# Sixteen slots in place of twelve for the value rows of six expert units, and a later load of one weight chunk

**Profile.** The page is one execution under the profiler, slowest core; times in us unless marked ns, Lnnn a source line. Parts: engine busy times, 40 slices in busy tenths (PEclk is TensorE's granted clock), DMA queues, the critical chain, the costliest instruction groups (busy, mean ns, idle before and its releaser), DMA issues.

```text
span 1628.7 us, 17534 instructions
## 1 busy us (share of the span) xinstructions
PE 1401.6 (86%) x6630; PEld 960.7 (59%) x6630; DVE 1020.6 (63%) x1845; ACT 534.8 (33%) x819; POOL 517.2 (32%) x553
## 2 busy tenths in 40 slices
PE   7999986977876777666776769999999999999998
PEld 6665655622322332222222337888999888699987
DVE  2245469555656655475753667677888466678864
ACT  3253320211111111110211315774444356354442
POOL 4000025567666766666666750000000000000000
PEclk9899998989879799889897999999999999999999
DMA  9323169899899999999999995424564554355642
GB/s 302 130 104 130 39 252 385 315 363 400 341 365 381 355 367 382 368 365 385 345 371 373 356 370 207 155 104 155 156 204 164 178 206 156 103 184 179 199 166 101
DMA packets 162723, 413.75 MB, mean 254 GB/s; under 512 B 11225, under 2 KB 57547, under 8 KB 162512
## 3 DMA queue, kind: packets, MB, share of 16 engines
q0 software_dynamic: 75632, 272.63, 44.3%
q1 hardware_dynamic: 86832, 139.94, 25.2%
q10 hardware_dynamic: 176, 0.07, 0.0%
HBM read 411.55 MB, written 1.05 MB: 253 GB/s over the span
## 4 chain that ended last, share of the span: by engine, by line
PE 59%; POOL 10%; issue 10%; DMA 8%; DVE 5%; another core or an unknown queue 4%; ACT 3%; DVEq 0%; SPq 0%; ACTq 0%
PE ps L1423 16%; PE ps L1268 11%; PE ps L1435 7%; PE ps L809 7%; POOL arena L3119 5%; PE ps L1156 3%; DMA arena<-in_peer_u,routes 2%; POOL ring L3130 2%; PE ps L1172 2%; PE ps L1139 2%; DMA wX<-in_peer_v,routes 2%; DVE arena L2665 1%; POOL mixed L3130 1%; PE ps L1196 1%
## 5 line engine op out<-in xcount | busy, mean ns | idle before, releaser
L2665 DVE SCALAR_TENSOR_TENSOR arena<-arena,ps 128x1024 f32<-128x1024 f32 x256 | 305.4, 1218 | 176.5 <-DMA arena<-in_peer_u,routes 142.2
L3119 POOL DMA_INDIRECT arena<-in_peer_u,routes x256 | 248.7, 972 | 117.6 <-issue 71.7
L1931 ACT ACTIVATE state<-cst,gatew 128x128 f32<-128x128 f32 x236 | 86.0, 396 | 469.5 <-remote 224.1
L2246 DVE TENSOR_TENSOR w_lo<-ring,w_hi 128x2048 fp32r<-128x2048 f32 x66 | 151.1, 2292 | 84.8 <-ACT w_hi L2060 84.8
L1268 PE MATMUL ps<-ring,state 128*128 128x512 f32 x308 | 155.0, 645 | 46.3 <-issue 38.2
L2060 ACT ACTIVATE w_hi<-ring 128x2048 fp32r<-128x2048 f32 x66 | 125.9, 1910 | 136.3 <-issue 71.8
L1268 PEld LDWEIGHTS ps<-ring,state 128*128 128x128 f32 x308 | 60.5, 204 | 137.3 <-issue 128.0
L1268 PE MATMUL ps<-wX,state 128*128 128x512 f32 x156 | 87.2, 684 | 52.8 <-issue 42.4
L1268 PE MATMUL ps<-proj,state 128*128 128x512 f32 x160 | 88.7, 678 | 41.7 <-issue 35.9
L3130 POOL DMA_INDIRECT ring<-in_peer_v,routes x84 | 82.4, 981 | 63.7 <-remote 28.5
L1423 PE MATMUL ps<-x_hi,w_hi 128*128 128x256 f32 x704 | 100.4, 283 | 0.0
(11 more groups left out here) (509 smaller groups left out, 2469.1 us busy)
## 6 DMA issues: line engine op xcount, KB each, us to landing
ring<-in_ffn_w_up SPq DMA_DIRECT2D x22, 2048.0 KB, 8.8
ring<-in_ffn_w_down SPq DMA_DIRECT2D x10, 2048.0 KB, 7.6
ring<-in_even_w_in SPq DMA_DIRECT2D x7, 2048.0 KB, 8.2
ring<-in_w_in SPq DMA_DIRECT2D x6, 2048.0 KB, 15.8
ring<-in_odd_w_in SPq DMA_DIRECT2D x6, 2048.0 KB, 8.7
ring<-in_peer_wq SPq DMA_DIRECT2D x3, 2048.0 KB, 16.5
ring<-in_w_out SPq DMA_DIRECT2D x2, 2048.0 KB, 7.7
arena<-in_peer_u,routes POOLq DMA_INDIRECT x256
```

The lines of the kernel that those rows point to most:

```text
L1931: do(diags[n % DIAGS], ident, ACT.Copy, scale=gatew[:, u * UROWS + b:u * UROWS + b + 1]).then_inc(diag_ready, 1)
L2246: v.tensor_tensor(w_lo[j % 2][:], w, w_hi[j % 2][:].bitcast(F32), ALU.subtract).then_inc(lo_ready, 1)
L2665: v.scalar_tensor_tensor(row, row, 1.0, token_tile(u // PAIR_UNITS), ALU.mult, ALU.mult, accum_out=dots[:, b:b + 1]).then_inc(u_used, 1)
L3119: pool.indirect_dma_start(arena[:, b % GATHER_SLOTS, :], None, a["peer_u"][0], route_of(u, b))\
```

**Timings so far.**

| what | us |
|---|---|
| median of 3 runs | 1628.18 |
| lowest and highest | 1627.61, 1630.56 |
| profiled execution, its own time | 1630.48 |
| its span | 1628.7 |

**Computes.**

```python
def peer_ffn(h, wq, sub_keys, u, v):
    ...
    expert = i1 * PEER_NKEYS + i2
    w = jax.nn.softmax(best_s, axis=-1)
    act = jax.nn.gelu(jnp.einsum('thkd,td->thk', u[expert].astype(f32), xt.astype(f32)))
    return jnp.einsum('thk,thkd->td', w * act, v[expert].astype(f32))

def first_block(...):
    ...
    h = h + peer_ffn(rmsnorm(h, ffn_norm[i]), peer_wq[i], peer_keys[i], peer_u[i], peer_v[i])
    gate = jax.nn.sigmoid(rmsnorm(h, ple_gate_norm[i]) @ ple_gate_w[i])
    h = h + (p[i] @ ple_proj[i]) * gate
```

**Change tried.** In the first six units the rows of `v` have sixteen slots. The four new ones lie in the ring place of the second chunk of `ple_gate_w`, so that this chunk is loaded only once TensorE has used the last row of the sixth unit there. The last two units go round in twelve slots as before. To free semaphores for the new slots, the hand-overs between TensorE and VectorE for the compressed keys and values, one semaphore each before, count on two; the rest of that renaming follows the pattern of the hunk with `ROWS_OF`.

```diff
--- before.py
+++ after.py
@@ -46,7 +46,8 @@
 PAIR_UNITS = UNITS // TT
 SK_ORDER = [0, 1, PAIR_UNITS, PAIR_UNITS + 1] + [c + PAIR_UNITS * tt for c in range(2, PAIR_UNITS) for tt in range(TT)]
 GATHER_SLOTS = 8
-VALUE_SLOTS = GATHER_SLOTS + 4
+VALUE_SLOTS = GATHER_SLOTS + 8
+LATE_SLOTS, LATE_UNITS = GATHER_SLOTS + 4, 2
 
 
 DIAGS = 8
@@ -69,10 +70,11 @@
 
 def value_slot(u, b):
 
-    return (u * UROWS + b) % VALUE_SLOTS
+    return (u * UROWS + b) % (VALUE_SLOTS if u < UNITS - LATE_UNITS else LATE_SLOTS)
 
 
 LAST_IN_RING = max(b for b in range(UROWS) if value_slot(UNITS - 1, b) >= GATHER_SLOTS)
+LAST_IN_GATE = max(b for b in range(UROWS) if value_slot(UNITS - LATE_UNITS - 1, b) >= LATE_SLOTS)
 
 
 def rows_in_slot(u, b):
@@ -399,7 +401,8 @@
         ple_weights = grid(wX[:, 0:2048], 2, D)
         v_slots = [mixed[:, 0, :], mixed[:, 1, :], reset[:], aTm[:].rearrange("p a n -> p (a n)"),
                    proj[:, 0:1024], wX[:, 2048:3072], wX[:, 3072:4096], proj[:, 1024:2048]]
-        v_slots += [ring[:, RING_PLACE[CHUNK_AT["peer_wq"] + 3][0], 1024 * j:1024 * j + 1024] for j in range(VALUE_SLOTS - GATHER_SLOTS)]
+        v_slots += [ring[:, RING_PLACE[CHUNK_AT["peer_wq"] + 3][0], 1024 * j:1024 * j + 1024] for j in range(LATE_SLOTS - GATHER_SLOTS)]
+        v_slots += [ring[:, RING_PLACE[CHUNK_AT["ple_gate_w"] + 1][0], 1024 * j:1024 * j + 1024] for j in range(VALUE_SLOTS - LATE_SLOTS)]
         query_rows = (reset[:], aTm[:].rearrange("p a n -> p (a n)"), mixed[:, 0, :], mixed[:, 1, :])
         rot, rot_sin = (wX[:, 0:2048].rearrange("p (t n) -> p t n", t=TT),
                         state[:].rearrange("p c n -> p (c n)")[:, 1024:3072].rearrange("p (t n) -> p t n", t=TT))
@@ -637,6 +640,8 @@
                 at, _, _, free = RING_PLACE[i]
                 if free:
                     sp.wait_ge(chunk_done, free)
+                if i == CHUNK_AT["ple_gate_w"] + 1:
+                    sp.wait_ge(v_pe_used, pe_rows_before(UNITS - LATE_UNITS - 1, LAST_IN_GATE + 1))
                 if i == CHUNK_AT["even_w_in"]:
                     sp.wait_ge(v_pe_used, pe_rows_before(UNITS - 1, UROWS) - 1)
                     sp.wait_ge(v_dve_used, vec_rows_before(UNITS - 1, LAST_IN_RING + 1))
@@ -445,10 +448,10 @@
         cl_add_done, cl_state_ready, cl_o_done = map(sem, (
             "cl_add_done", "cl_state_ready", "cl_o_done"))
         qk_ready, qk_turned, qk_read = map(sem, ("qk_ready", "qk_turned", "qk_read"))
-        blk_ready, hid_done, hid_ready, kvc_done, kvc_ready = map(sem, (
-            "blk_ready", "hid_done", "hid_ready", "kvc_done", "kvc_ready"))
-        kcd_ready, kc_turned, kcT_ready, vb_done, vb_ready = map(sem, (
-            "kcd_ready", "kc_turned", "kcT_ready", "vb_done", "vb_ready"))
+        blk_ready, hid_done, hid_ready, compressed_done, compressed_read = map(sem, (
+            "blk_ready", "hid_done", "hid_ready", "compressed_done", "compressed_read"))
+        ROWS_OF, VALUES_OF, KEYS_OF = 1, 2, 3
+        ROWS_READ, KEYS_NORMED, VALUES_READ, KEYS_READ = 1, 2, 3, 4
         cs_done, cs_shift, cs_exp, pc_ready, pc_turned, pcT_ready, oc_done = map(sem, (
             "cs_done", "cs_shift", "cs_exp", "pc_ready", "pc_turned", "pcT_ready", "oc_done"))
         s_done, s_shift, s_exp, p_turned, pT_ready, pv_done, o_read = map(sem, (
...
```

More of the change, by code:

```diff
@@ L956, in compressed_rows @@
                                   start=True, stop=True)
-                last.then_inc(kvc_done, 1)
+                last.then_inc(compressed_done, 1)
             def compressed_values():
-                pe.wait_ge(kvc_ready, 1)
-                mm(ps[0:NH * NCMP, 3, T:T + P], cview("sel")[0:NCMP, :], kvc[:, 2:4, :], start=True, stop=True).then_inc(vb_done, 1)
+                pe.wait_ge(compressed_read, ROWS_READ)
+                mm(ps[0:NH * NCMP, 3, T:T + P], cview("sel")[0:NCMP, :], kvc[:, 2:4, :], start=True, stop=True).then_inc(compressed_done, 1)
             def compressed_keys():
-                pe.wait_ge(kcd_ready, 1)
+                pe.wait_ge(compressed_read, KEYS_NORMED)
                 for g in range(NG):
                     last = nc.tensor.transpose(ps[:, 2, 256 + g * NCMP:256 + (g + 1) * NCMP], kcd[:, g, :, :], ident[0:NCMP, 0:NCMP])
-                last.then_inc(kc_turned, 1)
+                last.then_inc(compressed_done, 1)
             def peer_keys():
@@ L989, in compressed_scores @@
             def compressed_scores():
-                pe.wait_ge(kcT_ready, 1)
+                pe.wait_ge(compressed_read, KEYS_READ)
                 pe.wait_ge(qk_read, 4)
@@ L1008, in compressed_outputs @@
                 pe.wait_ge(pcT_ready, 1)
-                pe.wait_ge(vb_ready, 1)
+                pe.wait_ge(compressed_read, VALUES_READ)
                 for tt in range(TT):
@@ L2374, in _ @@
             dve.wait_ge(consts_in, 16)
-            dve.wait_ge(kvc_done, 1)
-            v.tensor_copy(kvc[:].rearrange("n a d -> n (a d)"), ps[0:NCMP, 3, 0:4 * DH]).then_inc(kvc_ready, 1)
-            dve.wait_ge(kvc_ready, 1)
+            dve.wait_ge(compressed_done, ROWS_OF)
+            v.tensor_copy(kvc[:].rearrange("n a d -> n (a d)"), ps[0:NCMP, 3, 0:4 * DH]).then_inc(compressed_read, 1)
+            dve.wait_ge(compressed_read, ROWS_READ)
             k = ROOTS.index("kc")
@@ L2383, in _ @@
                 ins = v.tensor_tensor(kcd[:, :, e, :], kvc[:, 0:2, :], over(r, (NCMP, NG, DH)), ALU.mult)
-            ins.then_inc(kcd_ready, 1)
-            dve.wait_ge(vb_done, 1)
+            ins.then_inc(compressed_read, 1)
+            dve.wait_ge(compressed_done, VALUES_OF)
             for g in range(NG):
@@ L2389, in _ @@
                 ins = v.tensor_tensor(vblock[:, hs, :], val, over(cview("blk")[0:NH * NCMP, hs], (NH * NCMP, NH // NG, DH)), ALU.mult)
-            ins.then_inc(vb_ready, 1)
-            dve.wait_ge(kc_turned, 1)
+            ins.then_inc(compressed_read, 1)
+            dve.wait_ge(compressed_done, KEYS_OF)
             v.tensor_scalar(kcT[:].rearrange("p g n -> p (g n)"), ps[:, 2, 256:256 + NG * NCMP], gcol[:, G_KC:G_KC + 1], None, ALU.mult)\
-                .then_inc(kcT_ready, 1)
+                .then_inc(compressed_read, 1)
             for side in range(2):
```

**Predicted.** The prediction took the kernel to be bound, where the change acts, by the gathers of expert rows. It summed 7 + 1 - 4 = 4 us less, giving 1624 us, range 1616 to 1633.

**Effect.** Run time stayed within half a per cent, up by 0.24%.

The changed kernel took 1635.50 us (median of 34 runs, 1629.13 to 1644.15), the kernel before 1631.58 us in the runs beside it (34 runs, 1626.23 to 1636.83). The ratio is 1.0024, with a 95% interval of 1.0014 to 1.0034: slower by 3.9 us, where 4 us less had been forecast, and above the forecast range.

A forecast was written before the change was run, and what follows sets the result against it.

The forecast's parts named there:

- the gathers of expert rows: Three stretches from 280 to 880 us: these bound the kernel, DMA busy 0.92 to 0.99 at 349 to 376 GB/s.
- 7 us of the value rows' 19.5 us of waits come back as time: Value gathers waiting for TensorE's use of a row, 20 times: about 7 of 19.5 us regained, most of it early.
- on something unnamed: Waits of value gathers whose end has no name: 56.1 us, set against the 19.5 us for TensorE.
- that wait, 28.4 us: Rows of u waiting for VectorE: 28.4 us, which more slots don't help.
- The charge for the load: The 2 MB load moved from 255.4 to about 800 us, DMA at 0.99: 5.6 us, of which 4 charged.
- The credit of 1 us for the room at the start: Start: the moved load leaves room for the first rows; 1 us, as key scores hold the sixth value gather anyway.
- The strongest way to the other side: Short waits wholly hidden behind transfers, load costing its full 5.6 us in the saturated stretch: 1633 us; chance of slower 0.27.

**Why the prediction was wrong.**

**The main cause.** The four more slots for value rows, and not the late load, made the kernel 3.9 us slower (1635.50 us against 1631.58). With the four slots alone, the load left early, it took 1.0031 (1.0016 to 1.0046) of the time before; with the load moved alone, 1.0002 (0.9990 to 1.0014). With the slots GpSimd stops less often ahead of value rows, and the waiting moves to its rows of `u` and to VectorE. From 306.5 to 975 us, GpSimd's waits ahead of value rows went from 84.8 to 44.9 us, its waits ahead of rows of `u` from 6.3 to 50.3 us, and VectorE's idle time in the choice of experts from 47.9 to 135.2 us. Ten slots go the other way on all three (96.7, 3.7 and 29.5 us).

**How far the way there is shown.** Sixteen slots let the gathers run up to sixteen rows ahead of TensorE. With all of the change kept but each value gather held until the row twelve ahead of it was used, the kernel took 1.0000 (0.9989 to 1.0010), which speaks for running ahead as the cause. But a form that held the gathers just as close by a second wait instruction, on another chip, took 1.0018 (1.0004 to 1.0033), and its waits were those of the slow kernels: 48.3 us ahead of value rows and 110.2 us in the choice. And sixteen slots left free were not run on the chip where the first form lost nothing. What all slow kernels share is that GpSimd's stops ahead of value rows are short; that the distance of the gathers alone decides it is not shown.

**What bounds the stretch.** The prediction said: the gathers of expert rows. That held. Of eight kernels compared, with ten, twelve or sixteen value slots and with the load early or late, all moved 365 to 369 GB/s over the stretch and ended within 0.31% of the kernel before.

**The step that failed: 7 us of the value rows' 19.5 us of waits come back as time.** Two things were wrong with it. First, the waits on slots were more than the 19.5 us credited to TensorE: 56.1 us that ended "on something unnamed" were set aside, but they fell to 29.2 us when slots were added. So about half of the unnamed ends ahead of value rows were probably waits for a slot. Second, and this turned the sign, no time came back from the 40 us that were removed: where the sum has 7 us less, the slots alone measured 0.31% more (0.16% to 0.46%; median 1635.11 against 1631.11 us). GpSimd issues a row of `u` and a row of `v` in turn. Rows of `u` kept their eight slots and VectorE frees those, so a value gather that is let go sooner only brings GpSimd sooner to a slot of `u` that is still held. The prediction named that wait, 28.4 us, and said that more slots don't help it; it had to ask what they would do to it.

**What the unbroken queue does to VectorE.** VectorE chooses experts in a chain of small instructions that each wait for the one before. The reading that fits the runs is that the waits on twelve slots make pauses in the issue of gathers in which this chain gets on, and that sixteen slots take them away. It fits the slow form with two waits as well, which had few such pauses. The delays themselves are not new with sixteen slots: the kernel before has 11 idle intervals of ScalarE of 10 us and more from 306.5 to 975 us, and the changed kernel 19. From the changed kernel, two stretches (busy us of PE, PEld, DVE, ACT, POOL; granted clock; DMA share; GB/s):

```profile
346.00:362.00 16.00, 6.95 (x8) 2.02 (x8) 7.41 (x17) 2.21 (x4) 10.85 (x12) 0.57 1.03 410
362.00:366.90 4.90, 0.00 (x0) 0.00 (x0) 0.12 (x1) 0.00 (x0) 0.00 (x0) 0.71 0.82 329
```

and its timeline there (start, us, engine, line, operation; in brackets the idle time ahead and what ended it):

```profile
361.92 0.19 DVE L2648 TENSOR_TENSOR gatew<-k2tok 128x32 f32<-128x32 f32 x1 [1.21 <-issue]
366.92 0.40 ACT L1936 ACTIVATE state<-cst,gatew 128x128 f32<-128x128 f32 x1 [10.10 <-remote]
367.09 0.93 POOL L3135 DMA_INDIRECT ring<-in_peer_v,routes  x1 [5.36 <-remote]
367.37 2.08 PE L1273 MATMUL ps<-aTm,state 128*128 128x512 f32 x2 [6.72 <-issue]
367.59 0.45 DVE L2651 CAST k2tok<-k2tok 128x32 f32<-128x32 uint32 x2 [5.47 <-remote]
```

With DMA at 410 GB/s, VectorE's CAST, which needs only VectorE's own work that ended at 362.11 us, starts 5.47 us later. ScalarE scales its next identity 10.10 us after the last, TensorE waits for that, GpSimd for TensorE, and all four go on within 0.7 us of each other, as the transfers under way run out: in 40 slices of 0.4 us from 355 us on, the DMA engines are busy until 366 us.

```profile
DMA  9999999999999999999999999993000002836998
```

Other such waits of ScalarE ended with the queue still full (those at 334.72, 345.91 and 356.42 us), so an empty queue isn't the only thing that ends them. Nor were these engines waiting for a load of instructions: from 317 to 366 us the DMA queues of instructions moved nothing.

The late starts of ScalarE reach VectorE and GpSimd by a second way. ScalarE works in order, and the GELU that VectorE needs for the weights stands behind scaled identities:

```profile
412.00 0.20 ACT L1884 ACTIVATE dots<-dots 128x16 f32<-128x16 f32 x1
...
412.23 0.17 DVE L2687 TENSOR_TENSOR gatew<-gatew,dots 128x16 f32<-128x16 f32 x1 [19.50 <-ACT dots L1884]
...
413.81 0.93 POOL L3124 DMA_INDIRECT arena<-in_peer_u,routes  x1 [6.63 <-DVE arena L2670]
```

VectorE had done its last product at 392.7 us, ScalarE scaled identities at 394.86, 403.99 and 411.69 us and only then came to the GELU, and GpSimd waited 6.63 us for VectorE to free a slot of `u`. VectorE's idle time ahead of `gatew` is 16.0 us in the kernel before and 40.5 us in the changed one.

The changed kernel's largest waits of VectorE from 306.5 to 975 us show what that adds up to:

```profile
DVE arena L2670 <- DMA arena<-in_peer_u,routes: 69.4, 49, 5.6
DVE gatew L2687 <- ACT dots L1884: 37.8, 2, 19.5
DVE k2tok L2622 <- issue: 21.3, 3, 8.7
DVE k2tok L2651 <- remote: 21.2, 3, 8.9
DVE k2tok L2622 <- remote: 19.2, 3, 9.1
```

The kernel before has instead:

```profile
DVE arena L2665 <- DMA arena<-in_peer_u,routes: 137.5, 91, 5.4
...
DVE k2tok L2613 <- remote: 14.2, 2, 8.8
```

In a kernel that keeps at most three gathers in flight, at 267 GB/s, no wait of the k2tok kind is left, and the chain runs step on step; but then the kernel takes 267 us more than the one before. So the full queue is shown to go with these delays; what in the chip holds the waiting engines is not shown. The Trainium skill, "SBUF — State Buffer", section "Who interferes with whom", states that DMA never contends with a compute engine and that TensorE and ScalarE never wait on anyone for a port. No trace here contradicts that for ports: the instructions that ran kept their length (1217 ns for a product, 1218 before), and only their starts were late.

**The charge for the load: 4 us, of up to 5.6.** It was mis-sized, and misplaced: the load was issued at 871.5 us, not at about 800, as TensorE uses a row well after it was gathered (the next unit's first row had been asked for at 843.7 us). With the load moved and twelve slots kept, the kernel took 1.0002 (0.9990 to 1.0014), between 1.6 us less and 2.3 us more. In the changed kernel the delay was 9.0 us at the first value row of the seventh unit, before the load was issued, and 4.8 us at that of the eighth, behind it, so no cost of the load shows there either. (The 9.0 us are no price of the slots: kernels with ten slots, and with twelve in the new places, reach that row at 841.7 and 842.6 us, against 843.7, and lost nothing.) That the 2.1 MB fitted into time that was being lost to waits is likely and not shown. The credit of 1 us for the room at the start isn't resolved: the first value row came 0.5 us earlier in the changed kernel and 2.1 us later with the load alone moved.

**The strongest way to the other side** was given as 1633 us, by waits wholly hidden and a load at full price. The time came out on that side, for another reason: the load cost nothing that could be measured, and the removed waits came back on rows of `u` and on VectorE. It lies 2.5 us above 1633 only because the base moved too: in the runs beside the changed kernel, the kernel before took 1631.58 us and not the 1628.18 us that the sum started from.

**Other explanations.** The new slots' place in SBUF is not it, as far as one chip shows: twelve slots of which four lay there took 0.9992 (0.9980 to 1.0005). TensorE's granted clock fell with the slots, from 0.968 with ten over 0.945 to 0.948 with twelve to 0.933 and 0.935 with sixteen (medians over runs), but ten slots with the highest clock gained no time (1.0002), so the clock follows the waits here and isn't the limit between ten and twelve; and the slow form with two waits had 0.954. That some of the 3.9 us at sixteen comes through it isn't ruled out. Nor can a single pair of profiles give the 3.9 us as a sum of waits: GpSimd's waits add up to 91.1 us before and 95.2 us after, but to 98.0 us with the late load alone, which lost nothing. VectorE's idle time is steadier, 275.4 to 276.9 us in the five kernels that lost nothing (the one before, the late load alone, twelve slots in the new places, sixteen held by one wait, and ten) and 280.7 to 283.2 us in the three that lost (the changed one, the slots alone, and the form held by two waits, at 1.0018). In a stretch of fixed length that idle time is what its work leaves over, so it says that work came late, and not why.

**What to carry to other kernels.**

Where one queue serves two streams in turn, more buffers for the one are worth only what the other's buffers allow: read which wait comes next, and what engine ends it, before crediting the removed wait. A wait whose end the profile can't name belongs to whatever the instruction waits for in the program; count it in. And where transfers already fill the stretch, a change of buffering moves waits and not time; more room for transfers can cost (0.24% and 0.31% here), and holding them back to the old distance cost nothing in one form (1.0000) and 0.18% in another.

**What the runs showed of the hardware.**

- While the DMA engines ran at about 410 GB/s without a break, ScalarE and VectorE came out of waits late, VectorE by 5.47 us behind its own last instruction in one case. ScalarE's starts then lay 10.5 to 11.2 us apart (324.21, 334.72, 345.91, 356.42 and 366.92 us in the changed kernel), although TensorE went on using a scaled identity every 2.56 us at first. The kernel before does the same, at 409 GB/s (326.80, 337.30 and 348.51 us).
- Three gathers of 0.5 MB in flight moved 267 GB/s, and the uncapped queue 365 to 369 on average over the stretch. The Trainium skill, "DMA: Bandwidth & Descriptors", section "Anatomy of one DMA — SWDGE (gpsimd) path", gives about 2.0 us fixed plus the bytes at 436 GB/s for one. By that a gather takes an estimated 3.2 us, and three in flight would fill the queue; the run shows that they don't.
- With the clock granted at 0.50 (the lower of the two levels, 1.2 and 2.4 GHz), the four matmul records of a value row spanned 3.78 us (from 356.87 us in the changed kernel), and 1.95 us at 1.00 (from 341.03 us). At the lower level TensorE is slower than the gathers, which bring a pair of rows in 2.56 us at 410 GB/s.
